# Attention with queries on the partitions and rows turned by DMA, in a hybrid decoder layer

## What was changed

Scores now have the queries on the partitions: a row of work is 128 queries of one head (32 rows per tile), and its keys, up to 2048, lie in the columns in chunks of up to 512, in five banks taken in turn. The choice of blocks and the causal triangle are added to the scores as large negative numbers, by further matmuls into the same bank. VectorE takes the negated maximum of each chunk and of the row, ScalarE takes the exponential with it as bias and sums the row as it goes. SyncE turns each row of weights (bf16) by a DMA transpose, so that the keys are on the partitions for the product with V; three buffers hold unturned rows and four turned ones. The denominators' reciprocals are split in two bf16 parts, set on diagonals by VectorE, and spread by two matmuls with ones for each head. Three of the four V panels (six groups) and three of the eight gate panels (six groups) move in between the rows, beside the convolution's, one group for each row; the convolution's first copy moves from VectorE to ScalarE, and the gates' sigmoid is made from a tanh.

```diff
...
-        PT = [sb("PT%d" % i, [128, T], BF16) for i in range(4)]
...
+        prow = sb("prow", [128, S], BF16)
+        P = [scra[:, 0:2, :].rearrange("p a b -> p (a b)").bitcast(BF16), prow[:],
+             scra[:, 2:4, :].rearrange("p a b -> p (a b)").bitcast(BF16)]
+        def PT(t):
+            return xf[(t + 1) % 2][:].rearrange("p a b -> p (a b)").bitcast(BF16).rearrange("p (s k q) -> p s k q", s=4, q=128)
...
+        def row_tiles(t, i):
+            return 4 * t + i % 4 + 1
+        def row_chunks(t, i):
+            nk = row_tiles(t, i)
+            return [(k, min(4, nk - k)) for k in range(0, nk, 4)]
+        def dense(t, i):
+            c, n = divmod(i, 4)
+            if c >= 8:
+                return ("GA", t, 1 + (i - 32) // 2, i % 2)
+            if n < 3:
+                return ("C", t, c, "hcb"[n])
+            return ("V", t, 1 + c // 2, c % 2) if c < 6 else ("GA", t, 0, c - 6)
...
-                def make_plane(h, n):
-                    b, before = take_bank(("P", t, h, n), 6, ("plane", t, h, n))
...
-                    e.matmul(pbk[bd][:, q0:T], lhsT=onesb[:], rhs=PT[pi][:, q0:T],
-                             start=first, stop=last, skip_group_check=True).then_inc(*sig("mm", "PV", t, h, kc))
...
+                def scores(i):
...
+                    chunks = row_chunks(t, i)
+                    for j, (k0, n) in enumerate(chunks):
+                        b, before = take_bank(("S", t, i, j), nbank["s"] % 5, ("expp", t, i, j))
+                        nbank["s"] += 1
                         open_bank(before)
-                        bd, before = take_bank(("DEN", t, h), 4 + h % 2, ("rden", t, h, 0))
+                        past = 2 if j < t else s // 2
+                        choice = t >= 2 and past > 0
+                        own = j == t
+                        ins = e.matmul(pbk[b][:, 0:n * 128], lhsT=hT[:, h, s * 128:(s + 1) * 128],
+                                       rhs=KT[:, h, k0 * 128:(k0 + n) * 128], start=True, stop=not (choice or own), skip_group_check=True)
+                        if choice:
+                            if i == 0 and j == 0:
+                                e.wait_ge(*at("selt", t))
+                            r0 = 8 * h + 2 * j
+                            ins = e.matmul(pbk[b][:, 0:past * 256], lhsT=selT[:, s * 128:(s + 1) * 128],
+                                           rhs=identb[:, r0:r0 + past].unsqueeze(2).to_broadcast([128, past, 256]),
+                                           start=False, stop=not own, skip_group_check=True)
+                        if own:
+                            ins = e.matmul(pbk[b][:, (n - 1) * 128:n * 128], lhsT=identb[:], rhs=tri[:],
+                                           start=False, stop=True, skip_group_check=True)
+                        ins.then_inc(*sig("mm", "S", t, i, j))
...
+                def values(m):
+                    h, u = divmod(m, 2)
+                    if u == 0:
+                        b, before = take_bank(("O", t, h), 5, ("ao", t, h))
                         open_bank(before)
                         e.wait_ge(*at("vva", t, h // 2))
                         e.wait_ge(*at("vvd", t, h // 2))
...
-                    e.matmul(pbk[bo][:, q0:T], lhsT=VV[:, kc, h * 128:(h + 1) * 128], rhs=PT[pi][:, q0:T],
-                             start=first, stop=last, skip_group_check=True)
-                    e.matmul(pbk[bd][:, q0:T], lhsT=onesb[:], rhs=PT[pi][:, q0:T],
-                             start=first, stop=last, skip_group_check=True).then_inc(*sig("mm", "PV", t, h, kc))
...
+                    sl = 2 * (m % 2)
+                    e.wait_ge(*at("turned%d" % sl, t, 2 * m))
+                    e.wait_ge(*at("turned%d" % (sl + 1), t, 2 * m + 1))
+                    nk = row_tiles(t, 2 * m + 1)
+                    ins = None
+                    for kc in range(nk - 1):
+                        ins = e.matmul(pbk[5][:, u * 256:u * 256 + 256], lhsT=VV[:, kc, h * 128:(h + 1) * 128],
+                                       rhs=PT(t)[:, sl:sl + 2, kc, :], start=(kc == 0), stop=False, skip_group_check=True)
+                    ins = e.matmul(pbk[5][:, u * 256 + 128:u * 256 + 256], lhsT=VV[:, nk - 1, h * 128:(h + 1) * 128],
+                                   rhs=PT(t)[:, sl + 1, nk - 1, :], start=False, stop=True, skip_group_check=True)
+                    ins.then_inc(*sig("mm", "PV", t, m))
+                def reciprocals(h):
+                    b, before = take_bank(("R", t, h), side_bank(), ("rcp", t, h))
+                    open_bank(before)
+                    e.wait_ge(*at("rden", t, h))
+                    e.matmul(pbk[b][:, :], lhsT=onesb[:], rhs=diag[:, 0:4, :], start=True, stop=False)
+                    ins = e.matmul(pbk[b][:, :], lhsT=onesb[:], rhs=diag[:, 4:8, :], start=False, stop=True)
+                    ins.then_inc(*sig("mm", "R", t, h))
+                for i in range(4 * NH + LAG):
+                    key = dense(t, i)
+                    dense_group(key, side_bank(), freed_dense(key))
+                    if t >= 2 and i == 0:
+                        b, before = take_bank(("GT", t), 5, ("selt", t))
+                        open_bank(before)
+                        e.wait_ge(*at("gsel", t, "own", 1))
+                        for s in range(4):
+                            ins = e.matmul(pbk[b][:, s * 128:(s + 1) * 128], lhsT=selr[:, s, :], rhs=identb[:], start=True, stop=True)
+                        ins.then_inc(*sig("mm", "GT", t))
+                    m, odd = divmod(i - LAG - 1, 2)
+                    if m >= 0 and odd == 0:
+                        values(m)
+                        if m % 2:
+                            reciprocals(m // 2)
+                    if i < 4 * NH:
+                        scores(i)
+                def gates(c):
                     for u in range(2):
                         key = ("GA", t, c, u)
...
+                        b, before = any_bank(key, freed_dense(key))
                         open_bank(before)
...
+                        gi = panel(t, "GA", c)
+                        group(key, b, panel_here(gi), 128 * u, 256, xchunk, 8, gi)
+                gates(3)
...
+                def exponentials(i):
+                    h, s = divmod(i, 4)
+                    chunks = row_chunks(t, i)
+                    e.wait_ge(*at("low", t, i))
+                    if i >= 3:
+                        e.wait_ge(*at("turned%d" % ((i - 3) % 4), t, i - 3))
+                    if s == 0 and h >= 2:
+                        e.wait_ge(*at("rden", t, h - 2))
+                    for j, (k0, n) in enumerate(chunks):
+                        e.activation(out=P[i % 3][:, k0 * 128:(k0 + n) * 128], in_=pbk[bank_of["S", t, i, j]][:, 0:n * 128],
+                                     func=AF.Exp, bias=low[:, i % 8, 4:5], scale=1.0,
+                                     accum_out=dens[:, h % 2, s, j:j + 1]).then_inc(*sig("expp", t, i, j))
...
+                def least(i):
+                    chunks = row_chunks(t, i)
+                    if i >= 8:
+                        e.wait_ge(*at("expp", t, i - 8, t))
+                    for j, (k0, n) in enumerate(chunks):
+                        e.wait_ge(*at("mm", "S", t, i, j))
+                        out = low[:, i % 8, j:j + 1] if t > 0 else low[:, i % 8, 4:5]
+                        e.tensor_reduce(out=out, in_=pbk[bank_of["S", t, i, j]][:, 0:n * 128], axis=AX.X, op=ALU.max,
+                                        negate=True).then_inc(*(sig("low", t, i, j) if t > 0 else sig("low", t, i)))
+                    if t > 0:
+                        e.wait_ge(*at("low", t, i, t))
+                        e.tensor_reduce(out=low[:, i % 8, 4:5], in_=low[:, i % 8, 0:t + 1], axis=AX.X, op=ALU.min).then_inc(*sig("low", t, i))
+                def heads_out(h):
+                    e.wait_ge(*at("rcp", t, h))
+                    e.tensor_tensor(out=hT[:, 8 + h, :], in0=pbk[bank_of["O", t, h]][:, :], in1=rbc[:],
+                                    op=ALU.mult).then_inc(*sig("ao", t, h))
+                def denominators(h):
+                    for s in range(4):
+                        e.wait_ge(*at("expp", t, 4 * h + s, t))
+                    e.tensor_reduce(out=den[:, h % 2, :], in_=dens[:, h % 2, :, 0:t + 1], axis=AX.X, op=ALU.add).then_inc(*sig("rden", t, h, "sum"))
+                    e.wait_ge(*at("rden", t, h, "sum"))
+                    e.reciprocal(out=den[:, h % 2, :], in_=den[:, h % 2, :]).then_inc(*sig("rden", t, h, "full"))
+                    e.wait_ge(*at("rden", t, h, "full"))
+                    e.tensor_copy(out=parts[:, 0:4], in_=den[:, h % 2, :]).then_inc(*sig("rden", t, h, "high"))
+                    e.wait_ge(*at("rden", t, h, "high"))
+                    e.tensor_tensor(out=parts[:, 4:8], in0=den[:, h % 2, :], in1=parts[:, 0:4], op=ALU.subtract).then_inc(*sig("rden", t, h, "parts"))
+                    e.wait_ge(*at("rden", t, h, "parts"))
```

(153 more changed lines are left out.)

306 lines of the change are left out of this document (100 added, 206 removed).

## The program it belongs to

```python
# 8 heads of 128; blocks of 256 keys; a query sees its own block (causally)
# and the 3 past blocks whose mean key scores highest
gate = where(past, einsum('bhsd,bhnd->bhsn', q, k_mean), -inf)
_, sel = top_k(gate, 3)
s_sel = where(slot_ok, einsum('hqd,hqnkd->hqnk', q, k[sel]) * scale, -inf)
s_own = where(k_pos <= q_pos, einsum('hqd,hkd->hqk', q, k_own) * scale, -inf)
p = softmax(concatenate([s_sel, s_own]))
y_attn = (p @ v) @ w_proj_attn
y_conv = (g_b * short_conv(g_c * h)) @ w_proj_conv     # 3 taps, per channel
out = (sigmoid(ga) * y_attn + sigmoid(gc) * y_conv) @ w_out
```

## Baseline

| | before |
|---|---|
| median of 3 runs | 1971.38 us (1968.88 to 1973.04) |
| the profiled execution: its time | 1966.96 us |
| its span on the slowest core | 1965.4 us |
| PE busy | 1776.8 us (90%) |
| DVE busy | 878.7 us (45%) |
| ACT busy | 614.0 us (31%) |
| chain that ended last, by engine | PE 84%, DVE 6%, issue 4%, ACT 3%, DMA 3% |
| DMA moved | 253.88 MB, mean 129 GB/s |

### Profiler output for the unedited kernel

One profiled execution on the slowest core, in us unless ns is written; L12 is line 12 of the kernel. 1 busy time (PEld: TensorE's weight loads), 2 busy tenths in 40 slices (PEclk: granted clock), 3 DMA queues, 4 the chain that ended last, 5 costly groups with the idle time before them and its releaser, 6 DMA issues.

```text
span 1965.4 us, 27402 instructions; the slowest of 8 cores (1957.7 to 1965.4 us)
## 1 busy us (share of the span) xinstructions
PE 1776.8 (90%) x8589; PEld 833.6 (42%) x8752; DVE 878.7 (45%) x1578; ACT 614.0 (31%) x1011; POOL 246.9 (13%) x510
## 2 busy tenths in 40 slices
PE   5989999999997999999996888999999688898895
PEld 2435444444444444444444343444444434343342
DVE  0234635434254525434244774452434567744325
ACT  1114412414223342413222434241232244432412
POOL 1111211111111101111110100111111000011110
PEclk9999999999998999999997999999999899999898
DMA  9986899999997669998995335899898723258592
GB/s 180 167 144 102 126 166 159 147 164 138 160 162 128 105 133 148 148 162 138 157 164 107 64 60 115 147 147 161 139 155 147 132 33 50 44 94 142 83 175 75
DMA packets 75561, 253.88 MB, mean 129 GB/s; under 512 B 7712, under 2 KB 11808, under 8 KB 75424
## 3 DMA queue, kind: packets, MB, share of 16 engines
q0 software_dynamic: 66368, 234.91, 74.9%
q1 hardware_dynamic: 9056, 17.22, 2.9%
HBM read 478.59 MB, written 8.39 MB: 248 GB/s over the span
## 4 chain that ended last, share of the span: by engine, by line
PE 84%; DVE 6%; issue 4%; ACT 3%; DMA 3%; DVEq 0%; ACTq 0%; POOL 0%; SPq 0%; POOLq 0%
PE pb L302 57%; PE pb L367 15%; PE pb L425 3%; PE pb L516 2%; PE pb L492 2%; PE pb L518 2%; DMA outT<-xf 2%; ACT PT L669 1%; PE pb L318 1%; DVE xf L838 1%; DVE PT L895 1%; PE pb L453 1%; DMA ring<-wpk 1%; PE pb L376 1%; PE pb L380 0%
## 5 line engine op out<-in xcount | busy, mean ns | idle before, releaser
L302 PE MATMUL pb<-xb,ring 128*128 128x512 bf16 x4424 | 1000.4, 381 | 45.6 <-DMA ring<-wpk 23.2
L302 PEld LDWEIGHTS pb<-xb,ring 128*128 128x128 bf16 x4512 | 441.1, 98 | 579.4 <-issue 63.5
L974 POOL DMA_DIRECT2D ring<-wpk x432 | 228.4, 529 | 1650.2 <-PE pb L302 926.2
L787 DVE TENSOR_TENSOR hT<-scr,pb 128x512 bf16<-128x512 f32 x176 | 120.5, 687 | 423.1 <-PE pb L302 354.2
L367 PE MATMUL pb<-hT,ring 128*128 128x512 bf16 x1380 | 303.7, 379 | 1.5
L669 ACT ACTIVATE PT<-pb 128x512 bf16<-128x512 f32 (+1 forms) x320 | 166.9, 531 | 288.5 <-PE pb L492 216.2
L633 ACT ACTIVATE scr<-pb 128x512 f32<-128x512 f32 x176 | 103.8, 597 | 346.7 <-PE pb L302 338.0
L367 PEld LDWEIGHTS pb<-hT,ring 128*128 128x128 bf16 x1408 | 137.7, 98 | 166.2
L302 PE MATMUL pb<-hT,ring 128*128 128x512 bf16 x751 | 170.6, 379 | 8.6 <-DVE hT L930 7.7
L734 DVE SCALAR_TENSOR_TENSOR xf<-pb,xf 128x512 f32<-128x512 f32 x96 | 66.2, 690 | 188.5 <-PE pb L367 174.8
L597 ACT ACTIVATE scr<-xf 128x512 f32<-128x512 f32 x84 | 52.9, 630 | 272.8 <-DVE xf L734 272.8
(11 more groups left out here) (68 smaller groups left out, 1027.9 us busy)
## 6 DMA issues: line engine op xcount, KB each, us to landing
ring<-wpk POOLq DMA_DIRECT2D x336, 512.0 KB, 7.0
ring<-wpk POOLq DMA_DIRECT2D x64, 704.0 KB, 12.2
xf<-xT SPq DMA_DIRECT2D x4, 2048.0 KB, 15.7
ring<-wpk POOLq DMA_DIRECT2D x32, 256.0 KB, 5.4
outT<-xf SPq DMA_DIRECT2D x32, 256.0 KB, 8.6
xb<-xT POOLq DMA_DIRECT2D x4, 1024.0 KB, 17.5
cstf<-cst SPq DMA_DIRECT2D x1, 384.0 KB, 4.7
vecs<-vec SPq DMA_DIRECT2D x1, 48.0 KB, 1.8
```

The source lines that it names most:

```text
L302: ins = e.matmul(pbk[b][:, :], lhsT=ring[slot][:, k * stride + col0:k * stride + col0 + 128], rhs=rhs(k), start=(k == 0), stop=(k == nk - 1))
L787: e.tensor_tensor(out=hT[:, j, :], in0=scr_u(j)[:], in1=pbk[bank_of["U", t, w, j, 1]][:, :], op=ALU.mult).then_inc(*sig("hid", t, w, j))
L974: e.dma_start(out=ring[slot][:, 0:f], in_=src).then_inc(*landed("slot%d" % slot, gi))
```

## On the chip

Run time went up by 4.7%.

The changed kernel is slower: the ratio of its time to that of the kernel before is 1.0468 (95% interval 1.0369 to 1.0566), about 92 us on 1971. Over all executions the medians are 2140.31 us (4) and 1972.21 us (4); these include executions in which the cores of one die ran disturbed, at a lower clock, in some of either kernel, so only the ratio, which leaves them out, is used. The profiled execution took 2071.14 us, its span on the slowest core 2069.6 us.

A forecast was written before the change was run, and what follows sets the result against it. TensorE was taken as the bound nearly everywhere; 39 us less TensorE work plus 35 us less idle time, minus 35 us of new stalls, gave about 39 us faster: 1934 us, range 1885 to 2035.

The forecast's parts named there:

- the size of the stalls: Tiles 0 to 3: TensorE held by the row's chain, VectorE's pace, score banks and waits on turned rows, put at 35 us.
- VectorE's reductions: Attention, all tiles: a maximum from PSUM for each of 320 chunks at 0.69 us, 88 us in tile 3.
- 64 units: TensorE in the attention: added reciprocal matmuls, counted in 512-column matmuls of 0.226 us, within 272 added units or 61 us.
- The removed work: TensorE: denominators (61 us) and planes (39.5 us) go, 61 us of new matmuls come; net about 39 us less.
- The planes: TensorE's work on planes in the kernel before, 39.5 us, was to go.
- The waits for planes: TensorE idle 64.4 us before the planes; besides the selection's 27, part of this and 46 us elsewhere, some 35, could go.
- waiting for the choice of blocks: Tiles 2 and 3 each open with a 13.4 us wait; the selection's 27 us was mostly to stay.
- the 39 us of the sum: Whole kernel: 39 us less TensorE work plus 35 us less idle time minus 35 us of stalls, about 39 us faster.
- The rival named first, the turning: Row transposes land in 8.6 us or more, some 1 us lost on each of 128 rows; near 2060 us; slower 0.33.

## Review

### Why the prediction was wrong

**Main cause.** The kernel became slower by 4.7% because the rows of attention weights, turned by DMA transposes beside the stream of weight panels, come late: TensorE waited 114.6 us for them on the profiled core. With seven eighths of the V, convolution, gate and output-projection panels left out (light panels; those projections then use old weights), and every transpose kept, that wait is 2.4 us and the ratio to the kernel before falls from 1.0468 to 0.9865, the span from 2069.6 to 1957.0 us. It takes both, the transposes and the stream: with plain copies of the same bytes beside the full weight traffic the wait is 17.6 us and the ratio 1.0064. Those copies also go in larger packets, so whether the small packets or the turning itself loses is not shown.

**The bound was named well, but not for DMA.** The prediction took TensorE as the bound and read the attention of tiles 2 and 3, where the DMA engines had 0.43 and 0.26 of their time busy. Windows over the mixers of tiles 0 and 1 show 0.95 and 0.71 before, and there the loss came: 47 and 49 us of the 104 us by which the span grew, against 16 in tile 2 and a gain of 7 in tile 3. The prediction counted the 35.7 MB of rows and not the room that each stage has beside its weight stream.

**The step that failed was the size of the stalls.** "These stalls, with waits on turned rows, at 35 us" was the term of the sum. Measured on the profiled core: 114.6 us for turned rows, 34.6 us for the bank of the spread reciprocals, 25.0 us for score banks that ScalarE had still to empty. That is 174.2 us for the 35. The last, with VectorE's reductions of 0.685 us for a full chunk (0.69 was put for them), is the part that the 35 us had most in view, and there it was about right. The first alone was more than three times the whole term. Less the waits that went (64.4 us before the planes, 17.8 before the old products with V), the new ones leave 92, about the 93 us by which TensorE's idle time grew.

**The reciprocals' bank was not seen.** The matmuls that spread them were costed by columns, 64 units of a 512-column matmul, and rightly (14 us busy for each of two groups of 32 matmuls, which overlap). But they share two banks with the projections, and the bank they get was last given to a convolution product that VectorE reads late. With a bank of their own in tiles 0 and 1 the wait fell from 34.6 to 4.1 us, of which 20.4 came back at the next projection.

**The removed work was put too high.** The sum had 39 us less work for TensorE: denominators and planes gone, three smaller kinds of matmul added. The planes were counted as 39.5 us, from durations that overlap. Four of their matmuls take 0.22 us back to back, one unit, so 384 are 96 units or about 21 us, and the net saving is 96 units, 21 us, not 39. (The unit of 0.226 us rests on a profile that lacks some matmul records; with all of them it is 0.223, which changes little.) With light panels and an own bank for the reciprocals PE is busy for 1765.5 us, some 20 less than the 1786 before.

**The clock was left out.** PE's busy time rose by about 12 us, to 1797.6, although it has 21 us less to do, and the mean granted clock fell from 0.974 to 0.949. After a wait of 11.4 us for a turned row, matmuls of 512 columns started 0.43 us apart instead of 0.22, at the half clock. Compared with the kernel with light panels and the own bank, the change has 113 us more idle time (272.0 against 158.7) and 32 us more busy time for the same instructions.

**What was right.** The waits for planes (64.4 us) went, and more of them than was counted on: 27 us of waiting for the choice of blocks, put down as two waits of 13.4, were mostly to stay, while the two were 24.9 us together and are gone. The gain exists where nothing delays the rows: with light panels and the own bank the ratio is 0.9779 (0.9697 to 0.9862), about 44 us less (41.2 by the spans, half of it busy time and half idle time, some 179 to 158.7 us). That this is near the 39 us of the sum is partly luck, since the removed work was 21 us and not 39, and no kernel that loads all its weights reached it: with full panels the own bank came to 1.0293. The rival named first, the turning, was put near 2060 us, and the two executions compared took 2055 and 2071; slower had a chance of 0.33. It had the right transfer but the wrong picture, so its number is partly luck too. It had every row delayed by a landing of 8.6 us, some 1 us lost on each of 128 rows; in the trace half of the rows land within 6.3 us, and a few take up to 28.6 us, so that 17 waits make up the 114.6 us, and the bank and the clock add their part.

**What stays open.** How the DMA engines share their time between the two streams was not isolated, nor what held three of SyncE's issues for 10.6 to 15.0 us, nor packet size against turning. The remainder of the plain-copy kernel over the one with light panels lies for the most part in the clock of its slower cores (0.956 for 0.970), without a cause that the runs show.

### What to carry to other kernels

Before a step of a tight chain is given to the DMA engines, read their busy share in that stage of the profile and not over the whole span, and ask what stream is already there: in the wait looked at closely, transposes in 256-byte packets got 5% of the traffic for 10 us beside weight panels in packets of 3.5 KB. Price the slowest landings and not the median (28.6 and 6.3 us here), for one late row empties TensorE and then costs its clock, above all where a stage runs out of other work: 68.5 of the 114.6 us were waited for the last two pairs of rows of a tile. And follow every small new matmul to the bank that it takes and to who reads that bank last.

### What the runs showed of the hardware

- A DMA transpose lands in 3.4 us at the median when the panels are light, and in 6.1 to 6.4 us, at most 28.6, beside the full panels. Plain copies of the same rows beside the full panels took 4.9 us, at most 10.5. In 2 us in which the panels were nearly still the transposes moved 270 GB/s.
- SyncE's queue takes 1.12 us at least for the issue of a transpose (median 1.3 to 1.4, up to 18.2 us while earlier rows are under way), and 0.46 us for a plain copy of the same row.
- An exponential that sums its row is followed by a read of the accumulator of 0.19 us of ScalarE, once for each chunk.
